# Two stages of a hybrid mixer merged into one, with the retention's masks applied per pair of heads

**Trace summary.** How to read it: one execution, slowest core, us unless ns; L and a number is a source line. 1 busy time by engine, 2 the same in 40 slices (tenths; PEclk the granted TensorE clock), 3 DMA queues, 4 the chain that set the end, 5 groups by cost and what they waited for, 6 DMA issues and landing times.

```text
span 2195.5 us, 30518 instructions; the slowest of 8 cores (2181.9 to 2195.5 us)
## 1 busy us (share of the span) xinstructions
PE 1473.0 (67%) x10289; PEld 948.0 (43%) x10338; DVE 1237.7 (56%) x1938; ACT 907.8 (41%) x1518; POOL 389.9 (18%) x412
## 2 busy tenths in 40 slices
PE   0276545669999753659847663567799876465993
PEld 0044233327884331428514332433688433243851
DVE  1276457748992133558627654864899323364953
ACT  1432645445550235345334344533655124544623
POOL 2043004610000120420003400371000002041000
PEclk9987677889999886779968776888899998677996
DMA  9447211073324291149624511005432433105853
GB/s 200 84 77 121 38 27 34 1 115 68 59 54 87 48 166 22 24 65 161 108 59 86 89 32 27 27 8 90 93 59 45 77 63 61 22 20 86 143 104 115
DMA packets 49671, 157.36 MB, mean 72 GB/s; under 512 B 14064, under 2 KB 22640, under 8 KB 40304
## 3 DMA queue, kind: packets, MB, share of 16 engines
q0 software_dynamic: 27360, 130.67, 34.9%
q1 hardware_dynamic: 22160, 24.74, 3.6%
HBM read 272.67 MB, written 13.39 MB: 130 GB/s over the span
## 4 chain that ended last, share of the span: by engine, by line
PE 32%; DVE 27%; issue 17%; ACT 9%; POOL 5%; DMA 5%; POOLq 4%; DVEq 1%; ACTq 1%; another core or an unknown queue 0%; SPq 0%; PEldq 0%
PE psd L777 11%; DVE uacc L1420 8%; PE psd L744 4%; DVE actT L1410 4%; POOLq L363 3%; DVE cacc L1295 3%; DMA wbuf<-wpk 3%; PE psd L661 3%; PE psd L479 3%; POOL X L1483 2%; POOL Vss L1477 2%; PE psd L602 2%; PE psd L507 2%; DVE tmpx L1089 2%; PE psd L762 1%
## 5 line engine op out<-in xcount | busy, mean ns | idle before, releaser
L762 PE MATMUL psd<-h2T,wbuf 128*128 128x258 bf16 x4224 | 480.9, 275 | 46.6 <-DVE h2T L1220 46.6
L762 PEld LDWEIGHTS psd<-h2T,wbuf 128*128 128x128 bf16 x4224 | 409.6, 98 | 118.0 <-issue 55.4
L353 POOL DMA_DIRECT2D wbuf<-wpk x172 | 92.1, 540 | 1441.9 <-PE psd L762 512.8
L777 PE MATMUL psd<-actT,wbuf 128*128 128x512 bf16 x1032 | 234.7, 388 | 22.7 <-DVE actT L1410 21.7
L1361 DVE SCALAR_TENSOR_TENSOR xT<-psd,modT,xT 128x512 f32<-128x512 f32 x96 | 72.1, 751 | 284.6 <-PE psd L777 199.3
L1422 DVE SCALAR_TENSOR_TENSOR uacc<-psd,pk,uacc 128x512 f32<-128x512 f32 x264 | 198.2, 751 | 28.1 <-DVE uacc L1420 0.9
L1074 ACT ACTIVATE uacc<-psd,pk 128x512 f32<-128x512 f32 x264 | 195.0, 767 | 40.7 <-PE psd L762 39.9
L1420 DVE SCALAR_TENSOR_TENSOR uacc<-psd,pk,uacc 128x512 f32<-128x512 f32 x264 | 196.5, 744 | 25.1 <-ACT uacc L1074 25.1
L777 PEld LDWEIGHTS psd<-actT,wbuf 128*128 128x128 bf16 x1056 | 105.3, 100 | 151.3 <-issue 32.5
L1062 ACT ACTIVATE uacc<-uacc 128x512 f32<-128x512 f32 x132 | 83.2, 630 | 194.0 <-DVE uacc L1422 194.0
L479 PE MATMUL psd<-wbuf,hT 128*128 128x384 bf16 x576 | 111.9, 347 | 41.3 <-DVEq L363 39.0
(11 more groups left out here) (202 smaller groups left out, 2185.0 us busy)
## 6 DMA issues: line engine op xcount, KB each, us to landing
wbuf<-wpk POOLq DMA_DIRECT2D x72, 1024.0 KB, 13.2
wbuf<-wpk POOLq DMA_DIRECT2D x32, 704.0 KB, 8.0
wbuf<-wpk POOLq DMA_DIRECT2D x24, 768.0 KB, 8.1
wbuf<-wpk POOLq DMA_DIRECT2D x32, 256.0 KB, 4.9
yT<-yo SPq DMA_DIRECT2D x24, 256.0 KB, 2.0
o_ssd<-Sst SPq DMA_DIRECT2D x24, 192.0 KB, 2.0
xT<-xT SPq DMA_DIRECT2D x8, 512.0 KB, 30.4
wbuf<-wpk POOLq DMA_DIRECT2D x8, 512.0 KB, 6.2
```

Of the source, the lines that this page charges most:

```text
L762: ins = e.matmul(out=pair(pd[u % 4])[:, s2, 0:258], lhsT=wv[:, kc, j * 128:(j + 1) * 128], rhs=B.h2T[:, kc, 2 * p + s2, :], start=(kc == 0 ...
L777: ins = e.matmul(out=ps[i % 7][:, :], lhsT=wv[:, kc, :], rhs=B.actT[:, kc, tb * 512:(tb + 1) * 512], start=(kc == 0), stop=(kc == 21))
```

**Starting point.**

- median of 3 runs: 2215.48 us (2204.5 to 2244.88)
- profiled execution: 2197.23 us, its span 2195.5 us
- busy over the span: PE, DVE, ACT, POOL: 67%, 56%, 41%, 18%
- first pass (4 segments): start of the masked products, start of `lru` on TensorE, last scan's copy, end of `ssdproj`: 183.8, 228.4, 292.3, 355.4 us
- last pass (2 segments): the same four: 1844.8, 1864.6, 1902.5, 1942.1 us
- stretch 265 to 295 us (second half of `lru`, first pass): PE busy 0.0 of 30 us, DVE 20.0, ACT 18.8; granted clock 0.50
- stretch 325 to 350 us (convolution of `ssdproj`): PE busy 22.9 of 25 us, DVE 22.4, ACT 19.7; granted clock 1.00
- one ScalarE table load: 1.28 us

**Reference program.**

```python
def mixer(h, states, p, pos):
    proj = h @ p['w_in']
    q, k, v, g, z, xbc, dt_raw, xl, gl = jnp.split(proj, offs, axis=-1)
    ...
    o, rf, rb = bidir_scan(q, k, v, v, la_f, la_b, s_ret[:, 0], s_ret[:, 1])        # (A) retention
    ...                                    # o normalised per head, times silu(g)
    xbc = jax.nn.silu(dwconv(xbc, p['ssd_conv_w'], p['ssd_conv_b']))                # (B) SSD
    xs, bm, cm = jnp.split(xbc, (W_SSD, W_SSD + G_SSD * N_SSD), axis=-1)
    dt_f = jax.nn.softplus(dt_raw + p['ssd_dt_bias'][0].astype(F32)).transpose(0, 2, 1)
    ...
    o, sf, sb = bidir_scan(cm, bm, xs_h * dt_f[..., None], xs_h * dt_b[..., None], ...)
    y_ssd = rmsnorm(y * jax.nn.silu(z.astype(F32)), p['ssd_norm_g']).astype(h.dtype)

    xl = dwconv(xl, p['lru_conv_w'], p['lru_conv_b'])                               # (C) RG-LRU
    def lru_dir(xd, d, h0):
        r = jax.nn.sigmoid(... p['lru_w_a'][d] ...)
        i = jax.nn.sigmoid(... p['lru_w_x'][d] ...)
        log_a = -LRU_C * r * jax.nn.softplus(-p['lru_lambda'][d].astype(F32))
        return rglru_scan(log_a, i * xd.astype(F32), h0)   # h = a*h + sqrt(1-a^2)*i*x, both directions
    y_lru = ((hf + jnp.flip(hb, axis=1)) * jax.nn.gelu(gl.astype(F32))).astype(h.dtype)

    out = jnp.concatenate([y_ret, y_ssd, y_lru], axis=-1) @ p['w_out']
```

**Modification.** The stages `lru` and `ssdproj` become one (`mid`), with one barrier less per pass. TensorE makes dt before the gates and z right behind them. ScalarE makes the decays of the forward direction, then the gate of z, then starts the convolution's blocks; the decays of the backward direction (`decays(1)`) come after tap `2 * ntb + 1` of the loop (block 5 of 14 with four segments, 3 of 7 with two). VectorE does a recurrence (`recur`) after the blocks 0 and 1, 6 and 8 (with two segments 0, 1, 3 and 4), and the final sums (`recurred`) after block 10 (5). The results of the convolution (`XStok`, `xsb`, `BCT`) lie over inputs and gates that the recurrence has finished with, so ScalarE waits for VectorE in two more places; the accumulators of the convolution are three instead of four. The initial SSD state is loaded behind the merged stage, for four segments only, and is a memset for two. In the retention a unit of work is a pair of heads: four score matmuls into a PSUM pair, one VectorE product of 1,024 columns, four matmuls; there are two buffers of masked scores instead of three.

```diff
-            R.sq = [AR.alloc(f"rsq{i}", [128, 512], BF16) for i in range(2)]
+            R.A = [AR.alloc(f"Am{i}", [128, 2, 2, 256], BF16) for i in range(2)]
+            R.sq = AR.alloc("rsq", [128, 512], BF16)
...
+            U, Z = Obj(), Obj()
+            AR.release(yc + 3 * ntok * 2)
+            U.xcb = AR.alloc("xcb", [128, 2, ntok], BF16)
             AR.release(mixer)
-            U = Obj()
             U.xc = AR.alloc("xc", [128, 2, ntok], F32)
-            U.xcb = AR.alloc("xcb", [128, 2, ntok], BF16)
             U.glT = AR.alloc("glT", [128, 2, ntok], F32)
+            ga = AR.mark()
             U.ga = [AR.alloc(f"ga{i}", [128, ntok], F32) for i in range(4)]
...
+            gb = AR.mark()
             U.gb = [AR.alloc(f"gb{i}", [128, ntok], F32) for i in range(2)]
...
+            gates = AR.mark()
             Z.SZ = AR.alloc("SZtok", [128, nch, 384], BF16)
-            Z.BCT = AR.alloc("BCT", [128, 4, ntok], BF16)
-            Z.XS = AR.alloc("XStok", [128, nch, 384], BF16)
             Z.Bt = AR.alloc("Btok", [128, nch, 256], BF16)
...
-            Z.ca = [AR.alloc(f"cacc{i}", [128, 2, 256], F32) for i in range(4)]
+            own = AR.mark()
+            Z.ca = [AR.alloc(f"cacc{i}", [128, 2, 256], F32) for i in range(3)]
+            U.ini = AR.alloc("ini", [128, 4], F32)
+            U.lst = AR.alloc("lst", [128, nseg, 4], F32)
+            if nseg == 4:
+                AR.release(mixer)
+            xs = AR.mark()
+            Z.XS = AR.alloc("XStok", [128, nch, 384], BF16)
+            kept = AR.mark()
             Z.xsb = [AR.alloc(f"xsb{i}", [128, 512], BF16) for i in range(2)]
...
+            U.gs = [AR.alloc(f"gs{i}", [128, 512], F32) for i in range(2)]
+            AR.release(ga)
+            Z.BCT = AR.alloc("BCT", [128, 4, ntok], BF16)
+            first = AR.mark()
...
+            AR.release(kept if nseg == 4 else mixer)
             Z.X = AR.alloc("X", [128, 2, 6, 128], F32)
+            Z.S0 = AR.alloc("S0s", [128, 2, 384], F32) if nseg == 4 else None
+            assert AR.top <= ga
+            AR.release(first)
+            Z.S = [AR.alloc(f"Sst{i}", [128, 2, 384], F32) for i in range(3)]
...
+            B.lru, B.ssd = U, Z
...
+            for o in OUTS if k[-1] in ("retscan", "ssdscan", "ssdproj") else ():
...
                 stage_end(q, e, "sp", l, g, "retscan")
                 q.wait_ge(*at("dve_lst", l, g))
                 e.dma_start(out=olru_d[l, :, seg0:seg0 + nseg, :], in_=B.lru.lst[:]).then_inc(*tick("out_lru", l, g, by=16))
-                stage_end(q, e, "sp", l, g, "lru")
-                for d in range(2):
+                stage_end(q, e, "sp", l, g, "ssdproj")
+                for d in range(2 if g == 0 else 0):
                     e.dma_start(out=B.ssd.S0[:, d, :], in_=s0ssd_d[l, d]).then_inc(*tick("ld_s0", l, g, "ssd", d, by=16))
-                stage_end(q, e, "sp", l, g, "ssdproj")
...
-                tb, fc, s2, hp = x // 12, x // 4 % 3, x // 2 % 2, x % 2
+            def scores(w):
+                tb, fc, s2 = w // 6, w // 2 % 3, w % 2
                 seg = slice((2 * tb + s2) * 256, (2 * tb + s2 + 1) * 256)
-                if x >= 3:
-                    q.wait_ge(*at("dve_rA", *K, x - 3))
-                for jb in range(2):
-                    c = 2 * (2 * tb + s2) + jb
-                    ins = e.matmul(out=ps[x % 3][:, jb * 256:(jb + 1) * 256], lhsT=R.KTp[:, hp, fc, c * 128:(c + 1) * 128], rhs=R.QT[:, fc, seg], start=True, stop=True)
-                ins.then_inc(*tick("pe_rsc", *K, x))
+                if w >= 2:
...
                 if y > 0:
                     q.wait_ge(*at("act_rln", *K, y - 1))
-                e.matmul(out=ps[5], lhsT=blk64[:], rhs=R.sq[y % 2][:], start=True, stop=True).then_inc(*tick("pe_rvar", *K, y))
+                e.matmul(out=ps[6], lhsT=blk64[:], rhs=R.sq[:], start=True, stop=True).then_inc(*tick("pe_rvar", *K, y))
 
             scores(0)
-            for x in range(12 * ntb):
-                tb, fc, s2, hp = x // 12, x // 4 % 3, x // 2 % 2, x % 2
-                y, s = x // 4, 2 * tb + s2
-                oc = ps[3 + y % 2][:, s2 * 256:(s2 + 1) * 256]
-                if x + 1 < 12 * ntb:
-                    scores(x + 1)
+            for w in range(6 * ntb):
+                tb, fc, s2 = w // 6, w // 2 % 3, w % 2
+                y, s = w // 2, 2 * tb + s2
+                oc = ps[4 + y % 2][:, s2 * 256:(s2 + 1) * 256]
+                if w + 1 < 6 * ntb:
+                    scores(w + 1)
                 late = ADA[l, g]["s"]
-                if x % 5 == 4 and x // 5 < len(late):
-                    pe_ada(q, e, 1 if (l, g) == (0, 1) else l, late[x // 5])
-                q.wait_ge(*at("dve_rA", *K, x))
-                if x % 4 == 0 and y >= 2:
+                if w % 3 == 2 and w // 3 < len(late):
+                    pe_ada(q, e, 1 if (l, g) == (0, 1) else l, late[w // 3])
+                q.wait_ge(*at("dve_rA", *K, w))
+                if s2 == 0 and y >= 2:
                     q.wait_ge(*at("dve_ryt", *K, y - 2))
-                for jb in range(2):
-                    ins = e.matmul(out=oc, lhsT=R.Vp[:, 2 * s + jb, 2 * fc + hp, :], rhs=R.A[x % 3][:, jb, :], start=(hp == 0 and jb == 0), stop=(g == 1 and hp == 1 and jb == 1))
-                ins.then_inc(*tick("pe_ro", *K, x))
-                if hp == 1 and g == 0:
+                for hp in range(2):
+                    for jb in range(2):
+                        ins = e.matmul(out=oc, lhsT=R.Vp[:, 2 * s + jb, 2 * fc + hp, :], rhs=R.A[w % 2][:, hp, jb, :], start=(hp == 0 and jb == 0), stop=(g == 1 and hp == 1 and jb == 1))
+                ins.then_inc(*tick("pe_ro", *K, w))
+                if g == 0:
                     q.wait_ge(*at("pool_Qs", l, s))
                     q.wait_ge(*at("dve_rSbf", l, nseg - 1))
                     for d in range(2):
                         ins = e.matmul(out=oc, lhsT=R.Sbf[:, s, d, fc, :], rhs=R.Qs[s % 2][:, d, fc, :], start=False, stop=(d == 1))
-                    ins.then_inc(*tick("pe_rin", l, x))
-                if x % 4 == 1 and y > 0:
+                    ins.then_inc(*tick("pe_rin", l, w))
+                if s2 == 0 and y > 0:
                     variance(y - 1)
...
+        def pe_mid(q, e, l, g, U, Z, hT, nseg):
+            nch, ntb = nseg * 2, nseg // 2
...
-            M.note("pe_lg", "piece", wi)
+            M.note("pe_lg", "piece", wl)
+            wv, wi = pe_piece(q, l, g, ("dt",))
+            q.wait_ge(*at("act_gl", *K, 2 * ntb - 2))
+            for c in range(nch):
+                for kc in range(8):
+                    ins = e.matmul(out=ps[6][:, c * 6:c * 6 + 6], lhsT=chunk(hT, kc, c), rhs=wv[:, kc, :], start=(kc == 0), stop=(kc == 7))
+            ins.then_inc(*tick("pe_sdt", *K))
+            M.note("pe_sdt", "piece", wi)
             for u in range(4):
                 for gt in range(2):
                     for p in range(ntb):
@@ -584,38 +613,22 @@
                             q.wait_ge(*at("dve_lconv", *K, 2 * ntb - 1))
                         q.wait_ge(*at("act_xcb", *K, (u % 2) * ntb + p))
                         e.matmul(out=ps[i % 6], lhsT=lruw[:, l * 8 + (u // 2) * 4 + gt * 2 + u % 2, :], rhs=U.xcb[:, u % 2, p * 512:(p + 1) * 512], start=True, stop=True).then_inc(*tick("pe_gate", *K, i))
-        def pe_ssdproj(q, e, l, g, Z, hT, nseg):
-            nch, ntb = nseg * 2, nseg // 2
-            K = (l, g)
...
-                for kc in range(8):
-                    ins = e.matmul(out=ps[6][:, c * 6:c * 6 + 6], lhsT=chunk(hT, kc, c), rhs=wv[:, kc, :], start=(kc == 0), stop=(kc == 7))
-            ins.then_inc(*tick("pe_sdt", *K))
...
                 for kc in range(8):
                     ins = e.matmul(out=ps[c % 6][:, 0:384], lhsT=chunk(hT, kc, c), rhs=wv[:, kc, :], start=(kc == 0), stop=(kc == 7))
                 ins.then_inc(*tick("pe_sz", *K, c))
             M.note("pe_sz", "piece", wi)
-            q.wait_ge(*at("dve_la", *K))
-            for kind in range(3):
-                for d in range(2):
-                    m = (TRI[d], STRICT[d], ONESF)[kind]
-                    o = 96 + (kind * 2 + d) * nch * 6
-                    ins = e.matmul(out=ps[6][:, o:o + nch * 6], lhsT=m, rhs=Z.la[:, d, :, :].rearrange("p a b -> p (a b)"), start=True, stop=True)
-            ins.then_inc(*tick("pe_sm", *K))
 
...
                 if 2 <= x < 5 * ntb + 2:
                     turn(x - 2)
+                if x == ntb + 1:
+                    q.wait_ge(*at("dve_la", *K))
+                    for kind in range(3):
+                        for d in range(2):
+                            m = (TRI[d], STRICT[d], ONESF)[kind]
+                            o = 96 + (kind * 2 + d) * nch * 6
+                            ins = e.matmul(out=ps[6][:, o:o + nch * 6], lhsT=m, rhs=Z.la[:, d, :, :].rearrange("p a b -> p (a b)"), start=True, stop=True)
+                    ins.then_inc(*tick("pe_sm", *K))
             if 7 * ntb < 5 * ntb + 2:
...
-            ntb = nseg // 2
```

(122 more changed lines are left out.)

81 lines of the change are left out of this document (29 added, 52 removed).

**Effect.** Run time went down by 1.3%.

The changed kernel took 2185.62 us (median of 5 runs, 2165.73 to 2259.24), the kernel before 2204.5 us beside it; the ratio is 0.987, 95% interval 0.9831 to 0.9909: within 2%, a gain of some 29 us by that ratio. The profiled execution's span fell from 2195.5 to 2164.2 us. Busy time hardly moved (PE 1473.0 to 1485.2 us, DVE 1237.7 to 1234.1, ACT 907.8 to 901.9), so what went is waiting.

What follows compares the result with a forecast made beforehand. No one engine limits the first pass's 53.2 us of serial alternation; VectorE bounds the convolution behind it. Terms 2 x (4 + 3 - 1.5) + 2 x (7 + 1.5), about 28 us, gave 2169, set higher at 2180 us, range 2150 to 2212.

Steps and rivals of the forecast that it cites:

- The sum: Whole program: 2 x (4 + 3 - 1.5) + 2 x (7 + 1.5), about 28 us gained of the profiled 2197, 1.3%.
- term for the merged stage: Merged stage: net gain of about 4 us in each large pass and 7 us in each pass with two segments.
- two smaller terms: Retention by pairs gains 3 us per large pass, 1.5 per small; initial state's load costs about 1.5 per large pass.
- The first block starts some 35 us earlier: First pass: with z under the decays, VectorE starts its first block about 18 us after the first decay, 35 us earlier.
- The three parts forecast: Before VectorE's first block: forward decays and dt 10 us, gate of z 5, first block's matmuls and tap 3.
- Most is given back in a loop bound by VectorE: Convolution loop, large pass: recurrences cost 16.5 us, final sums 5.5, VectorE's idling at the backward decays about 9.
- The 20: Two segments, first tap to stage's end: 15.7 us grow by 10 for recurrences, 3 for sums, 7 for the stall.
- The 27: Two segments: the first tap comes some 27 us earlier.
- the 7 us of gain: Two segments: net gain of the merged stage per pass, earlier first tap less the longer stretch to the stage's end.
- Half the handoffs in the retention, 9 us: Retention: 24 products of 688 ns become 12 of about 1.2 us; 3 us gained per large pass, 1.5 per small.
- The initial state's load behind the barrier, 1.5 us in each large pass: Initial state's load, moved behind the barrier: costs about 1.5 us in each large pass.
- The other side: Every pass: ScalarE's stall and shorter buffering (three accumulators, two mask buffers) cost twice as much; time ends near 2215 us.

**Why the prediction was right, point by point.**

The prediction summed to a gain of about 28 us and gave 2180 us with a range of 2150 to 2212. The kernel took 2185.62 us, ratio 0.987 (0.9831 to 0.9909), and the mean span of the eight cores fell by 28.3 us. The sum is right, and so is its term for the merged stage; two smaller terms were too large and cancelled in part.

**The main cause.** TensorE makes z (the input of the SSD branch's gate) and dt, and then the first block of the SSD convolution, while ScalarE is still at the recurrence's decays, instead of behind the whole recurrence and a barrier. From the last gate to the end of the merged stage the four passes took 24.4 us less (288.1 to 263.7, mean of eight cores); 22 were forecast for this (4 for each large pass, 7 for each small one; measured 4.1, 7.1, 4.5 and 8.7). With z held back until the forward decays were done, and all else as changed, that stretch grew by 22.8 us, to 286.5, and the ratio rose to 0.9943 (0.9922 to 0.9964).

**The first block starts some 35 us earlier.** Right: the first tap came 37.7 us earlier in the first pass, in a profile that ran 3.8 us ahead at the last gate, so by 34. The three parts forecast were 10 us for the forward decays and dt, 5 for the gate of z, 3 for the first block; the timeline has 10.4, 7.0 and 3.1 (262.61, 273.01, 279.97 and 283.06 us). The gate took longer because ScalarE waited 2.3 us for z's last chunks.

**Most is given back in a loop bound by VectorE.** Right, and this is why the change is worth so little. In the first pass the stretch from first tap to last gate of the convolution grew by 30.6 us (34.9 to 65.5) where 31 were forecast: the recurrences and final sums at their own price, and a stall of 9.39 us behind the sixth block, while ScalarE makes the backward decays. The whole loop waits on a tap that ScalarE comes to only after them. The forecast was about 9 us with three table loads of 1.28 us; two of the three stand in the stall, the third behind the tap that ends it. For two segments the stretch from the first tap to the stage's end grew by 15 to 16 us (18.2 and 19.0 to 34.1, mean of the cores) where 20 were forecast, and the first tap came 23 and 24 us earlier behind the last gate (36.6 and 37.0 to 13.5 and 13.2) where 27 were forecast. The 20 were too large in two of their terms: the recurrences took some 8 us where 10 were forecast, and the stall was 5.43 where 7 were. The 27 were too large because I had read the tap of the second block (1925.79 us) as that of the first (1923.0). The two errors nearly cancel in the 7 us of gain; that part is luck.

**What the sum shows and the prediction didn't draw.** VectorE stands idle for 18.82 us ahead of its first block, then does some 21 us of recurrence and sums (the 30.6 us without the stall) inside the only stretch where it is the limit. With all of the recurrence done ahead of the loop, and the backward decays right behind the forward ones, the kernel took 2118.64 us, ratio 0.9624 (0.9607 to 0.9641), and the stretch fell by 49.1 us more. With only the two forward recurrences moved ahead the ratio was 0.9793 (0.9745 to 0.9841), and the stall was still 9.39 us. So the merge held about 73 us of gain, and its order of work gave up two thirds. Of the 49.1 us about 30 are the stalls (9.39 in each large pass, 5.43 in each small one); the rest is mostly idle time of VectorE that was filled. The idle time did not hold the whole recurrence: the decays must come first, and with all of it ahead VectorE still stood idle for 9.9 us and began its first block 13.8 us later.

**Half the handoffs in the retention, 9 us.** With one product per pair of heads instead of per head, 3 us were forecast for each large pass and 1.5 for each small one. Too large: this was the most mis-sized term. The masks per pair alone, in the kernel before, gave 0.9984 (0.9973 to 0.9995), 3.5 us, and the stretch of the retention fell from 147.8 to 144.3 us in the four passes. The step that failed was to count the halved handoffs as time on the path. In the changed kernel with the retention put back to one head, the stretch took 147.4 us instead of 145.0, but the mean span of the cores was not longer (2157.6 against 2161.9 us). A product of 1,024 columns takes 1215 ns for 2 x 692, a saving of 6.1 us over 36 pairs in all; and the stretch also holds waits that the pair doesn't touch: in the first pass before the change the chain held 10.21 us of waiting for one piece of weights and 2.78 and 1.59 us for GpSimd's products.

**The initial state's load behind the barrier, 1.5 us in each large pass.** Wrong, it costs nothing visible. VectorE does wait 3.71 us for it. But with the load moved ahead, VectorE waited 1.74 us for TensorE instead, and the way from the end of the merged stage to the MLP's first tap was 146.4 and 146.7 us against 145.2 and 146.0. In the changed kernel the chain of waits runs through GpSimd's products there, from 348.69 us on, and not through this wait. A wait is no price when it isn't on the chain.

The retention gave 6.2 us less than the 9 forecast, the merged stretch 2.4 more, and 1.5 came from the stretch between the recurrence's first tap and its last gate, which the sum didn't hold. The scan and output projection took 1.5 us less, where the load was to add 3, and the rest of the program 1.9 more. That brings 28 to 28.3. The closeness is partly luck; the sizes of the merged stage's gain in the large passes and of the stall there are not. Luck too is how near 2180 lies to 2185.62: the sum itself gave 2169, and the profiled execution took 2165.73.

**The other side.** The prediction's way to a slower kernel named twice the stall and the shorter buffering. The stall came at 9.39 us in the large passes, as priced, and at 5.43 in the small ones. Of the three accumulators instead of four little shows: with the recurrence ahead of the loop, and still three, the idle time before the taps was 3.9 us in the first pass; with four it was 9.0, of which 5.63 stood ahead of the first block, so 3.4 inside the loop. Of the two mask buffers nothing shows: with them the retention's stretch was shorter both times, by 2.4 and 3.5 us.

ScalarE's page in the Trainium skill, "ScalarE: Activation LUTs", under "What ACT_TABLE_LOAD costs", gives about 1283 ns for the load and a drain of about 1380 ns with it, about 2.66 us for each switch. The load is 1.28 us here too; the drain is not seen: in the stall the load began 0.01 us after the instruction ahead of it ended (304.00 + 0.58 to 304.59) and the exponential began 0.02 us after the load (304.59 + 1.28 to 305.89). An estimate by the page's figure gives 8.0 us for the three switches; by the trace they cost 3.8, of which 2.6 in the stall, and the measurement decides.

**What to carry to other kernels.**

When two stages are merged, list for each engine where it is the limit and where it is idle, and move work from the first into the second: here the merge put 21 us of VectorE's work into the one stretch that VectorE bounds, right behind 18.8 us in which it stood idle. Moving it ahead, together with the backward decays that stalled the loop, was worth twice the merge itself (49.1 against 24.4 us): about 30 us of it for the stalls, the rest for the idle time. Ask also what that idle time waits for; here it could take the first recurrences only once ScalarE had made their decays. A long piece of work in an in-order engine that also feeds a pipelined loop can cost nearly its whole length (here 9.7 us of decays and 9.39 us of stall), so try it before or behind the loop. Price a removed handoff only where the chain of waits shows it ending a wait.

**What the runs showed of the hardware that was not expected.**

GpSimd's products of 128x384 in bf16 took nearly twice as long beside products of VectorE with both inputs in SBUF. In the first microseconds of the SSD scan VectorE waits for its load in the changed kernel, and works in the kernel before. The same instructions there (min/median/max ns), changed kernel 348.6 to 351.6 us, then the kernel before, 355.6 to 358.6 us:

```profile
L1511 POOL TENSOR_TENSOR Vss<-XStok,dte x4: 820/820/826, 348.7 to 351.1; 128x384 bf16<-128x384 bf16 x4
```

```profile
L1477 POOL TENSOR_TENSOR Vss<-XStok,dte x2: 1535/1575/1615, 355.7 to 357.3; 128x384 bf16<-128x384 bf16 x2
```

With the load moved ahead in the changed kernel the first two took 1534 and 1622 ns again. GpSimd ended its sixteen products in 17.68 us with the late load, and in 18.51 us both in the kernel before and with the load moved ahead. So VectorE's wait sped up the work that the chain runs through, and this goes far to tell why the late load cost nothing. The Trainium skill, "SBUF — State Buffer", section "SBUF: two separate sides", says that an instruction of VectorE with two inputs in SBUF and one of GpSimd that reads SBUF lock each other out of a shared pair of ports for the whole instruction. The two rows agree: VectorE's products in that stretch of the kernel before (0.96 and 1.40 us) read two tensors in SBUF. Beside a product of VectorE with one input in PSUM, the next in the same kernel, GpSimd kept its short time:

```profile
359.85 0.96 DVE L1321 TENSOR_TENSOR Sst<-psd,Sst 128x768 f32<-128x768 f32 x1 [1.74 <-PE psd L652]
L1477 POOL TENSOR_TENSOR Vss<-XStok,dte x2: 824/824/824, 358.8 to 359.5; 128x384 bf16<-128x384 bf16 x2
```
